# Merging and output product in one block, router from unnormed turned rows, top-k of the long sequence in two halves

## What was changed

Merge and route become one block, without the barrier between them. The output weights are loaded one chunk of up weights earlier and split during merging: ScalarE makes their hi parts between the merged tiles 2 to 5, GpSimd all eight lo parts behind the lo parts of the up weights 4 to 7 (before: VectorE and GpSimd four each, ahead of the output product). The lo parts of the up weights have four buffers. The output product counts each half of 512 columns. The router's turn takes the residual rows `h` as soon as their half is added; the gain is multiplied into the router weights once, and the row's scale is put on the logits. The square sums are taken in two halves. The experts read normed rows as before. In the top-k, sequence 0 has two rows for each expert, of 256 and 272 tokens, each sorted by itself; the second list is reversed, and for each slot the larger value of the two lists is taken. Some buffers and the ring of the experts' weights lie elsewhere. The removed lines that are only moved are left out below.

```diff
@@ -1495,26 +1495,72 @@
         sp.dma_start(w[:, :, :], g.io["w_hyena_up"][0].rearrange("(j p) n -> p j n", p=P)[:, :, c0:c0 + WCH]).then_inc(g.up_w_in[i % 4], 16)
 
 
-def stage_merge(g):
+def stage_route(g):
 
     nc, io, S = g.nc, g.io, g.sem
-    mhi, mlo = g.mhi, g.mlo
-    top = g.sb.at
     sb = g.sb
+    mhi, mlo, ident = g.mhi, g.mlo, g.ident
+    top = sb.at
+    NTOK = len(TOK_TILES)
+    NW = 2 * NCH
     sb.at = g.up_split_at
     uhi = sb("up_in_hi", [P, KT, T], F32R)
     ulo = sb("up_in_lo", [P, KT, T], F32R)
+    sb.at = g.up_rows_at
+    olo = sb("wo_lo", [P, KT, D], F32R)
+    wlo = [sb("wu_lo", [P, GROUP, WCH], F32R) for _ in range(4)]
...
+    EE = 64 + E
+    ROWS = (slice(0, E), slice(32, 32 + E), slice(64, EE))
+    PART = 2 * P
+    WIDE = LENS[0] - PART
+    parts = sb("affinity_by_token", [P, NTOK, EE])
+    af = [sb(f"affinity{x}", [EE, WIDE]) for x in range(2)]
+    rounds = -(-CAPS[0] // 8)
+    val = sb("top_values", [EE, 8 * rounds])
+    ix = sb("top_index", [EE, 8 * rounds], U32)
+    both = sb("slots_by_expert", [EE, 2, SLOTS])
+    by_slot = sb("lists_by_slot", [P, 2, EE])
+    pick = sb("pick", [P, 4, E])
...
             for i in range(4, NW):
-                sp.wait_ge(wl, i - 3)
+                sp.wait_ge(upd, 4 * (i - 3))
                 load_up_weights(sp, g, i)
-                if i == 5:
+                if i == 4:
 
                     sp.wait_ge(u_lo, KT)
                     for k in range(KT):
-                        sp.dma_start(g.w_out[:, k, :], io["w_out"][0, k * P:(k + 1) * P, :]).then_inc(g.w_out_in[k], 16)
-                if i % 2 == 1:
-                    load_sig(i // 2)
-            for m in range(NW // 2, KT):
+                        sp.dma_start(raw[:, k, :], io["w_out"][0, k * P:(k + 1) * P, :]).then_inc(g.w_out_in[k], 16)
+                if i == 5:
+                    load_sig(2)
+                    load_sig(3)
+            for m in range(4, KT):
                 load_sig(m)
+
+            sp.wait_ge(upd, 4 * NW)
+            load(0)
+            load(1)
+            sp.dma_start(gain[:, :], io["norm_ffn_g"][0].partition_broadcast(P)).then_inc(cin, 16)
+            sp.wait_ge(gd, 2 * KT)
+            sp.dma_start(wr[:, :, :], io["w_router"][0].rearrange("(t p) e -> p t e", p=P)).then_inc(cin, 16)
+            for k in range(KT):
+                sp.dma_start(gcol[:, k:k + 1], io["norm_ffn_g"][0, k * P:(k + 1) * P].rearrange("(p a) -> p a", a=1)).then_inc(cin, 16)
...
+
+            sp.wait_ge(prod, 2 * NTOK)
+            for n in range(3, RING):
+                load_chunk(sp, g, n)
...
                 act.activation(uhi[:, k, :], up(k), ACT.Copy).then_inc(u_hi, 1)
+
+            def out_weights(k):
+                act.wait_ge(g.w_out_in[k], 16)
+                act.activation(ohi[:, k, :], raw[:, k, :], ACT.Copy).then_inc(o_hi, 1)
...
             for m in range(KT):
-                for h in range(2):
-                    act.wait_ge(summed, 2 * m + h + 1)
-                    act.activation(mhi[:, m, h * HALF:(h + 1) * HALF], mm_[:, :], ACT.Copy).then_inc(m_hi, 1)
-
-                    i = m + 2
-                    if h == 0 and m % 2 == 0 and i < NW:
+                i = m + 2
+                if m % 2 == 0 and i < NW:
+                    weights(i)
+                for b in range(2):
+                    act.wait_ge(summed, 2 * m + b + 1)
+                    act.activation(mhi[:, m, b * HALF:(b + 1) * HALF], mm_[:, :], ACT.Copy).then_inc(m_hi, 1)
+
+                    if m % 2 == 1 and b == 1 and i < NW:
                         weights(i)
-                    if h == 1 and m % 2 == 1 and i < NW:
-                        weights(i)
+                    if 2 <= m < 6:
+                        out_weights(2 * (m - 2) + b)
+
+            for i, (t0, m) in enumerate(TOK_TILES):
+                if i >= 2:
+                    act.wait_ge(st[i % 2], 16 * (i // 2))
+                for b in range(2):
+                    act.wait_ge(h2d, 2 * i + b + 1)
+                    act.activation(hn[i % 2][0:m, b * BANK:(b + 1) * BANK], h[i % 2][0:m, b * BANK:(b + 1) * BANK], ACT.Square,
+                                   accum_out=ss[0:m, b, i:i + 1]).then_inc(sq, 1)
+                act.wait_ge(mean, i + 1)
+                act.activation(rs[0:m, i:i + 1], ss[0:m, 2, i:i + 1], ACT.Sqrt).then_inc(root, 1)
+                act.wait_ge(trn, i + 1)
+                if i:
+                    act.wait_ge(lmm, i)
+                act.activation(hT[:, 0:4, 0:m], g.ps[4][:, :].rearrange("p (k t) -> p k t", k=4)[:, :, 0:m], ACT.Copy).then_inc(t_act, 1)
+            act.wait_ge(own, NTOK + 4)
+            act.activation(lg[:, :, :], lg[:, :, :], ACT.Exp).then_inc(exd, 1)
+            act.wait_ge(aft, 1)
+            act.activation(af[0][ROWS[1], 0:PART], g.ps[7][ROWS[1], PART:2 * PART], ACT.Copy).then_inc(af_act, 1)
+            act.activation(af[0][ROWS[1], PART:WIDE], g.ps[6][ROWS[1], 0:WIDE - PART], ACT.Copy).then_inc(af_act, 1)
+
...
+            link = linked(dve, own)
+            dve.wait_ge(m_lo, 2 * KT)
+            nc.vector.memset(parts[:, :, :], 0.0)
+            nc.vector.memset(af[0][:, :], -1.0)
+            nc.vector.memset(both[:, :, :], 0.0)
+            link(nc.vector.memset(lg[:, :, :], 0.0))
+            dve.wait_ge(cin, 16 * (KT + 2))
+            nc.vector.tensor_tensor(wrg[:, :, :], wr[:, :, :], gcol[:, :].unsqueeze(2).broadcast_to([P, KT, E]), ALU.mult).then_inc(gained, 1)
+            for i, (t0, m) in enumerate(TOK_TILES):
+                dve.wait_ge(hin[i % 2], total[i + 1][i % 2])
+                for b in range(2):
+                    dve.wait_ge(prod, 2 * i + b + 1)
+                    nc.vector.tensor_tensor(h[i % 2][0:m, b * BANK:(b + 1) * BANK], acc[i % 2][b][0:m, :],
+                                            h[i % 2][0:m, b * BANK:(b + 1) * BANK], ALU.add).then_inc(h2d, 1)
+                dve.wait_ge(sq, 2 * i + 2)
+                link(nc.vector.tensor_tensor(ss[0:m, 2, i:i + 1], ss[0:m, 0, i:i + 1], ss[0:m, 1, i:i + 1], ALU.add))
+                nc.vector.tensor_scalar(ss[0:m, 2, i:i + 1], ss[0:m, 2, i:i + 1], 1.0 / D, EPS, ALU.mult, ALU.add).then_inc(mean, 1)
+                dve.wait_ge(root, i + 1)
+                nc.vector.reciprocal(rs[0:m, i:i + 1], rs[0:m, i:i + 1]).then_inc(scaled, 1)
+                dve.wait_ge(scaled, i + 1)
+                if i < NTOK - 1:
+                    nc.vector.scalar_tensor_tensor(hn[i % 2][0:m, :], h[i % 2][0:m, :], rs[0:m, i:i + 1], gain[0:m, :],
+                                                   ALU.mult, ALU.mult).then_inc(hnd, 1)
+                dve.wait_ge(trn, i + 1)
+                if i:
+                    dve.wait_ge(lmm, i)
+                nc.vector.tensor_copy(hT[:, 4:8, 0:m], g.ps[5][:, :].rearrange("p (k t) -> p k t", k=4)[:, :, 0:m]).then_inc(t_dve, 1)
+                if i == NTOK - 1:
+                    nc.vector.scalar_tensor_tensor(hn[i % 2][0:m, :], h[i % 2][0:m, :], rs[0:m, i:i + 1], gain[0:m, :],
+                                                   ALU.mult, ALU.mult).then_inc(hnd, 1)
+                dve.wait_ge(lmm, i + 1)
+                nc.vector.tensor_scalar(lg[0:m, i, :], g.ps[6][0:m, 0:E], rs[0:m, i:i + 1], None, ALU.mult).then_inc(lgd, 1)
+            dve.wait_ge(lgd, NTOK)
+            link(nc.vector.tensor_reduce(red[:, 0, :], lg[:, :, :], AX.X, ALU.max))
+            link(nc.vector.tensor_tensor(lg[:, :, :], lg[:, :, :], red[:, 0, :].unsqueeze(2).broadcast_to([P, NTOK, E]), ALU.subtract))
+            link(nc.vector.memset(by_slot[:, :, :], 0.0))
+            dve.wait_ge(exd, 1)
...
+            for rows, a, b in ((ROWS[0], 0, 2), (ROWS[1], 2, 5), (ROWS[2], 4, NTOK)):
+                last = nc.vector.tensor_tensor(parts[:, a:b, rows], lg[:, a:b, :], red[:, 1, a:b].unsqueeze(2).broadcast_to([P, b - a, E]),
+                                               ALU.mult)
+            last.then_inc(afd, 1)
+            dve.wait_ge(aft, 1)
+
+            nc.vector.tensor_copy(af[0][ROWS[0], 0:PART], g.ps[7][ROWS[0], 0:PART])
+            link(nc.vector.tensor_copy(af[0][ROWS[2], 0:LENS[1]], g.ps[6][ROWS[2], LENS[0] - BANK:T - BANK]))
+            dve.wait_ge(af_act, 2)
...
+            c0 = CAPS[0]
+
+            nc.vector.tensor_copy(both[ROWS[0], 0, 0:c0], val[ROWS[0], 0:c0]).then_inc(bd, 1)
+            nc.vector.tensor_copy(both[ROWS[1], 0, 0:c0], val[ROWS[1], c0 - 1::-1]).then_inc(bd, 1)
+            nc.vector.tensor_copy(both[ROWS[2], 0, c0:SLOTS], val[ROWS[2], 0:CAPS[1]]).then_inc(bd, 1)
+            nc.vector.tensor_copy(both[ROWS[0], 1, 0:c0], ix[ROWS[0], 0:c0]).then_inc(bd, 1)
+            nc.vector.tensor_scalar(both[ROWS[1], 1, 0:c0], ix[ROWS[1], c0 - 1::-1], float(PART), None, ALU.add).then_inc(bd, 1)
+            nc.vector.tensor_scalar(both[ROWS[2], 1, c0:SLOTS], ix[ROWS[2], 0:CAPS[1]], float(STARTS[1]), None, ALU.add).then_inc(bd, 1)
+            dve.wait_ge(btd, 1)
+
```

(166 more changed lines are left out.)

129 lines of the change are left out of this document (24 added, 105 removed).

## The computation

```python
merged = sigmoid(g_a) * (a_out @ w_attn_up[i]) + sigmoid(g_h) * (h_out @ w_hyena_up[i])
h = h + merged @ w_out[i]
h = h + _expert_choice(_rmsnorm(h, norm_ffn_g[i]), w_router[i], w_exp_gate[i], w_exp_up[i], w_exp_down[i])

def _expert_choice(hn, w_router, w_gate, w_up, w_down):
    ...
    cap = max(1, (CAPACITY_FACTOR * n) // N_EXPERTS)
    aff = jax.nn.softmax(jnp.matmul(t, w_router), axis=-1)
    g, idx = lax.top_k(aff.T, cap)
    xe = t[idx]
    hid = jax.nn.silu(xe @ w_gate) * (xe @ w_up)
    ye = hid @ w_down * g[..., None]
    out = jnp.zeros_like(t).at[idx.reshape(-1)].add(ye.reshape(-1, D))
```

## The kernel as it stood

| | |
|---|---|
| time, median of 3 runs | 2021.56 us (2019.93 to 2024.53) |
| profiled execution, its own time | 2017.06 us |
| its span | 2015.3 us |
| TensorE busy | 1853.8 us (92%) |
| VectorE busy | 1422.7 us (71%) |
| ScalarE busy | 1197.4 us (59%) |
| GpSimd busy | 331.4 us (16%) |
| mean granted TensorE clock | 0.963 |
| merge, first to last matmul of the up products | about 657 to 727.6 us |
| route, output product to slot lists | 741.7 to 871 us |

### Its profile

One profiled execution on the slowest core, in us unless ns is written; L12 is line 12 of the kernel. 1 busy time (PEld: TensorE's weight loads), 2 busy tenths in 40 slices (PEclk: granted clock), 3 DMA queues, 4 the chain that ended last, 5 costly groups with the idle time before them and its releaser, 6 DMA issues. The chain is left out here.

```text
span 2015.3 us, 25182 instructions
## 1 busy us (share of the span) xinstructions
PE 1853.8 (92%) x9294; PEld 1444.4 (72%) x9294; DVE 1422.7 (71%) x1433; ACT 1197.4 (59%) x1321; POOL 331.4 (16%) x219
## 2 busy tenths in 40 slices
PE   5999999969997979759999999999999999999992
PEld 5989777848886968537777777777777777777772
DVE  4664211127665562369999999999999999999993
ACT  4225656634443221237777777777777777777772
POOL 1124111135542230120011001001000110011010
PEclk8999999979998989879999999999999999999996
DMA  5332121164113744359999999999999999999974
GB/s 188 104 83 89 57 73 65 40 182 109 31 42 107 240 156 160 142 213 371 363 376 381 377 375 377 383 382 374 370 389 382 377 372 386 374 379 382 382 271 146
DMA packets 239110, 506.50 MB, mean 251 GB/s; under 512 B 20795, under 2 KB 55459, under 8 KB 238984
## 3 DMA queue, kind: packets, MB, share of 16 engines
q1 hardware_dynamic: 228536, 484.63, 66.7%
q0 software_dynamic: 10512, 21.05, 4.4%
HBM read 474.64 MB, written 31.00 MB: 251 GB/s over the span
## 5 line engine op out<-in xcount | busy, mean ns | idle before, releaser
L2056 DVE TENSOR_TENSOR we_lo<-w_ring,we_hi 128x2048 fp32r<-128x2048 f32 x380 | 860.3, 2287 | 77.5 <-ACT we_hi L2022 72.5
L2022 ACT ACTIVATE we_hi<-w_ring 128x2048 fp32r<-128x2048 f32 x380 | 724.6, 1915 | 98.8 <-PE bank L246 98.6
L244 PE MATMUL bank<-we_hi,gathered_turned_hi 128*100 128x512 f32 x1024 | 406.9, 397 | 1.4 <-DVE gathered_turned_lo L2060 1.4
L246 PE MATMUL bank<-we_hi,gathered_turned_lo 128*100 128x512 f32 x1024 | 403.1, 394 | 0.0
L245 PE MATMUL bank<-we_lo,gathered_turned_hi 128*100 128x512 f32 x1024 | 402.4, 393 | 0.0
L246 PEld LDWEIGHTS bank<-we_hi,gathered_turned_lo 128*100 128x100 f32 x1024 | 168.5, 165 | 69.6
L244 PEld LDWEIGHTS bank<-we_hi,gathered_turned_hi 128*100 128x100 f32 x1024 | 168.7, 165 | 65.7 <-issue 1.7
L245 PEld LDWEIGHTS bank<-we_lo,gathered_turned_hi 128*100 128x100 f32 x1024 | 168.5, 165 | 65.2
L244 PE MATMUL bank<-normed_hi,w_hi 128*128 128x400 f32 x544 | 199.3, 366 | 11.4 <-ACT gate_sig L635 6.9
L244 PE MATMUL bank<-we_hi,hidden_turned_hi 128*100 128x512 f32 x512 | 203.8, 398 | 0.0
L245 PE MATMUL bank<-we_lo,hidden_turned_hi 128*100 128x512 f32 x512 | 201.2, 393 | 0.0
(11 more groups left out here) (274 smaller groups left out, 2598.5 us busy)
## 6 DMA issues: line engine op xcount, KB each, us to landing
w_ring<-in_w_exp_gate SPq DMA_DIRECT2D x64, 2048.0 KB, 13.7
w_ring<-in_w_exp_up SPq DMA_DIRECT2D x64, 2048.0 KB, 13.2
w_ring<-in_w_exp_down SPq DMA_DIRECT2D x64, 2048.0 KB, 15.1
w_raw<-in_w_in SPq DMA_DIRECT2D x68, 256.0 KB, 4.1
gate_rows<-gate_sig SPq DMA_DIRECT2D x16, 400.0 KB, 2.5
sig_pair<-gate_rows SPq DMA_DIRECT2D x8, 800.0 KB, 5.0
hy_conv_rows<-u_conv SPq DMA_DIRECT2D x12, 400.5 KB, 3.3
w_out<-in_w_out SPq DMA_DIRECT2D x8, 512.0 KB, 8.0
```

Of the source, the lines that this page charges most:

```text
L244: nc.tensor.matmul(out, whi, xhi, start=first, stop=False)
L246: return nc.tensor.matmul(out, wlo, xhi, start=False, stop=last)
L2022: act.activation(whi[(2 * k + half) % 4][:, :], ring[k % RING][:, half * HC:(half + 1) * HC], ACT.Copy).then_inc(w_hi, 1)
L2056: nc.vector.tensor_tensor(wlo[u][:, :], ring[k % RING][:, half * HC:(half + 1) * HC], whi[u][:, :].bitcast(F32), ALU.subtract).then_inc(w_ ...
```

## Forecast, written ahead of the run

TensorE was taken to bound the changed part, except at the border of merging and output product and in VectorE's router and top-k chain. -16.0 - 3.5 - 5.7 + 4.5 = -20.7, so 2001 us, range 1994 to 2010.

## Measured

The edit saved 0.51% of the run time.

The changed kernel takes 2010.51 us (median of 6 runs, 2008.76 to 2012.84), the kernel before 2020.99 us in the same comparison: ratio 0.9949, interval 0.9938 to 0.996. It is faster by 10.3 us (8.1 to 12.5 us), where 20.7 us were forecast, and the time lies 0.5 us above the range given.

The account below looks back on a forecast made before the run.

Parts of the forecast that it names:

- -16.0 us at the border: Between merging and output product: splitting output weights during merging lets the product follow the last up projection at once, -16.0 us.
- -3.5 at the router's tail: Router's last tile: turning unnormed rows takes the norming and about half of add and square off the path, -3.5 us.
- -5.7 in the top-k: Top-k on VectorE: 26 narrower passes save 7.0 us, less about 1.3 us for merging the halves, -5.7 us.
- +3 in merging: Merging: GpSimd's eight output-weight splits delay the up weights' lo parts and slow VectorE's gating, +3 us.
- +1.5 for the small loads: Eight column loads of the gain, issued behind the last gating and ahead of the first residual add, +1.5 us.
- 1.9 us of half clock: Output product's start: TensorE restarts at half clock after its 14.1 us wait, losing about 1.9 us.
- The forecast's case of a slower kernel: Merging: eight GpSimd splits, 25 us, all hold TensorE up and stretch gating some 5 us more; 2026 us, chance slower 0.02.
- merging the halves: Top-k: six to eight new small operations to merge the halves cost about 1.3 us.

## Looking back

### Why the prediction was wrong: half of the gain lay behind two other bounds

The direction was right; the size was twice the measured one. The sum was -16.0 us at the border, -3.5 at the router's tail, -5.7 in the top-k, +3 in merging and +1.5 for the small loads. By the traces it was -16.3 at the border, -0.1 for tail and top-k together, +6.5 in merging, nothing for the small loads and +0.9 in the experts' stage, whose work did not change: about -9.1 us.

**Main cause of the measured gain: the border.** The output weights are now split during merging, and no longer between merging and the output product. The forecast was that TensorE's 14.1 us of idle time between merging and output product, and 1.9 us of half clock after it, would go. They went: the product starts in the same microsecond in which the up matmuls end, with a granted clock of 1.00 where it was 0.50 (the lower level, 1.2 GHz, after TensorE had stood). Up to there the kernel gained 7.7 us net of what merging gave back, and to the last residual add 2.2 us more. That it comes from splitting the output weights meanwhile, and that the missing barrier alone does not bring it, is shown by the kernel that keeps the single block and splits them behind merging on GpSimd: 11.7 us slower than the changed kernel and level with the one before (1.0007, 0.9996 to 1.0017).

**Merging: the term that was mis-sized.** It was put at +3 us, without a working; the up matmuls took 6.5 us longer (73.9 to 80.4). The splits themselves cost more than that: without GpSimd's eight splits merging takes 71.8 us and the kernel 8.5 us less. The price of the splits is 8.6 us; the rest of the new order in merging (hi copies of the even chunks ahead of the gating, loads released by TensorE) gave 2.1 us back, and was not taken apart. The forecast's case of a slower kernel counted the eight splits as 25 us, from four that took 12.3 us beside VectorE's own four; placed behind merging, without those, eight took 18.7 us. By its own terms that case also ends near 2028 us and not at 2026. The mechanism is the one named: VectorE's add of the gated pair takes 0.57 us alone and 2.25 us beside a GpSimd split of 2.39 us. What the +3 left out is how the delays add up along the engines. Six of the adds were drawn out where three were before. ScalarE makes every second hi part of the up weights only behind the last add of a group of four, and GpSimd takes the lo part behind that and behind splits of the output weights in its queue. So TensorE waited 2.2, 1.3 and 2.2 us, where its waits before were about 0.5 us each, and the granted clock fell to 0.79 in the 8 us around the first of these waits. By the Trainium skill, SBUF — State Buffer, section "Who interferes with whom", a VectorE instruction with two SBUF inputs contends with a GpSimd instruction that reads SBUF, and one with at most one SBUF input outside the 2-port modes does not. The trace agrees with both halves: 1165 against 594 ns for the add, 567 ns in either case for the product out of PSUM.

**Router's tail and top-k: the step that failed.** The forecast took 3.5 us off the tail, since rows are turned before they are normed, and 5.7 us off the top-k, since its passes are half as wide. Both were added up as if VectorE's chain alone decided when the experts start. The chain's parts did shrink: residual add to logits by 2.5 us, a pass from 0.70 to 0.44 us, the 26 passes with their copies by 7.2 us. Yet from the last residual add to the experts' first matmul it is 42.8 us, before 42.9: of 9.2 us forecast, 0.1 arrived. By the two traces: -2.5 (tail), +0.3 (softmax), -7.2 (top-k), +7.4 (a stalled copy), +1.3 (merging the halves, as forecast), +0.6 (end of the block to the first matmul). What stood in the way:

- The first copy behind the top-k took 7.59 us. It came at 853.92 us, while GpSimd was in its four splits of the experts' weights, and ended with the last of them. With the splits moved behind the lists it took 0.18 us. Before, the same copy came at 869.31 us, 3.4 us after GpSimd was done, so its row of 0.18 us gave no warning.
- Without that stall little more would have come, since the block ends only when GpSimd does. With the splits moved behind the lists, the next step came 19.6 us after the lists were ready. In the changed kernel GpSimd ended at 861.5 us and the lists were ready at 864.5, so an estimate from these two is that at most about 3 of the 7.4 us were free.
- The halved top-k itself put GpSimd's end back. ScalarE now waits 2.9 us for the turned affinities before it makes the hi parts that GpSimd splits, and the splits start 11.2 us after the last residual add. With the old top-k put back they start after 7.5 us, and the experts' first matmul comes 40.9 us after that add: there 2.0 us of the tail's gain arrive, which the halved top-k uses up again.
- With GpSimd's splits of the experts' weights replaced by plain copies on ScalarE a third bound follows. The weight loads filled the DMA engines until about 864 us, and the first gather, issued among them, landed in 8.7 us in place of some 5. The lists were 7.4 us sooner, the experts' first matmul only 3.9 us (38.9 us after the last residual add). By the times it was 2.6 us, about as much as the intervals can tell apart.

So the halved top-k brings no gain that these times show: put back to 48 rows of 528 columns alone, it leaves the ratio at 0.9949 (0.9935 to 0.9962), and with GpSimd free of those splits the halved and the whole top-k give 0.9936 and 0.993. That GpSimd's splits end just ahead of the lists could be read before: they ended at 865.9 us and the lists at 871.2. That slack of 5.3 us is less than the 5.7 us forecast for the top-k alone. The tail's part moves GpSimd's start as well, since ScalarE's hi parts follow the softmax: with the old top-k the splits start 2.5 us sooner after the last residual add than before.

**The small loads** were put at +1.5 us. They cost TensorE nothing that the trace shows: VectorE waited 4.1 us for the gain's columns, until 748.95 us, and TensorE has no wait between 737.89 us and the last tile.

### What to carry to other kernels

Before a shortened chain is credited, list what else must end at the same barrier, and how long before the chain it ends: the gain is at most the smallest of these distances, here 5.3 us to GpSimd's splits, and a queue of loads after that. Ask also whether the change moves one of these others: here it put GpSimd's start back. Beside GpSimd's splits, VectorE's two-input adds and a plain copy within SBUF were held in these traces, while products read from PSUM and the top-k passes were not. A wait removed at a border is worth its row in the chain of waits when the work is done meanwhile, less what that work costs where it now runs (here 8.6 us); taking the barrier away, with the work left behind merging and on one engine in place of two, brought nothing.

### What was not expected of the hardware

A copy of 66 columns from SBUF to SBUF waited past the end of one GpSimd instruction. It came at 853.92 us, 1.5 us into the third of four queued splits, and ended only when the fourth had. The third and fourth split:

```profile
852.37 9.09 POOL L1809 TENSOR_TENSOR we_lo<-w_ring,we_hi 128x2048 fp32r<-128x2048 f32 x2
```

The two-input adds in merging waited for one split at a time (2.25 us beside one of 2.39), but no other split followed at once behind the one that they met. In the kernel before, four two-input splits on VectorE and four on GpSimd were queued side by side, and took turns:

```profile
735.15 12.37 DVE L1814 TENSOR_TENSOR wo_lo<-w_out,wo_hi 128x1024 fp32r<-128x1024 f32 x4 [0.76 <-ACT wo_hi L1784]
```

GpSimd's four ran from 734.18 us for 12.27 us, each of the later ones 3.3 us long where one alone takes 2.4, so a queue on GpSimd does not always keep VectorE out. The Trainium skill, SBUF — State Buffer, section "Who interferes with whom", has the loser blocked for the whole instruction of the winner; here the copy was blocked for two, and the measurement decides. Why the copy did not get in between them stays open. The top-k passes over 272 columns ran at 0.42 to 0.44 us beside GpSimd and without it.
